# Four more 1024x1024 matrices as three rounded products, other layer norm sums, smaller first loads

## The diff under test

Four phases, `mix_out1`, `branch_a`, `branch_b` and `cross_out`, become split phases; only `conv_out` stays plain. Their inputs get a rounded copy by ScalarE and a low part by VectorE (`low_mixed1`, `low_values`, `low_output`), and their weights the parts that the other split phases have; GpSimd makes both halves of the low parts for `branch_a` 2 and 3, `branch_b`, and the first two chunks of `mix_out1` and `cross_out`. GpSimd also takes over four products of the gated HGRN output. In `branch_a`, `mix_out1` and `cross_out` the first chunk is done with all but the last one or two blocks of the input first (`split_late`). The layer norm's mean is added up by GpSimd during `heads1` for six of eight blocks, and its squares by VectorE for seven. The table is loaded in two parts, and the first squares and the first weights wait for pieces of `h_in`.

```diff
-SPLIT = ("heads1", "mem_v", "up1", ..., "mix_out2", "cross_q", "up2", ...)
+PLAIN = "conv_out"
-    ("mix_out1", 1, (6, 5, 7, 0), (2,) * 4),
+    ("mix_out1", 1, (0, 1, 2, 3), (2,) * 4),
...
# sync: first loads
-            sp.wait_ge(res_in, 64)
-            sp.wait_ge(table_in, 16)
+            sp.wait_ge(res_in[1], 16)
...
+                    if phase == "heads1" and c == 1:
+                        sp.dma_start(table[:, FIRST_W:], a["table"][:, FIRST_W:]).then_inc(rest_in, 16)
# scalar
-            sc.dma_start(table[:, :], a["table"]).then_inc(table_in, 16)
+            sc.dma_start(table[:, 0:FIRST_W], a["table"][:, 0:FIRST_W]).then_inc(table_in, 16)
-            sc.wait_ge(res_in, 64)
             for k in range(KB):
+                if k % 2 == 0:
+                    sc.wait_ge(res_in[k // 2], 16)
                 act_fn(sq[:, k, :], res[:, k, :], ACT.Square, squared)
...
# tensor
+            def split_late(phase, high_x, low_x, width, ready, late):
+                high, low = weight_parts(phase, 0)
+                ...
+                products(high, high_x, range(KB - late), begin=True)
+                products(high, low_x, range(KB - late))
+                wait_low(phase, 0, 0)
+                products(low, high_x, range(KB - late))
+                return lambda: (products(high, high_x, range(KB - late, KB)), products(low, high_x, range(KB - late, KB)),
+                                products(high, low_x, range(KB - late, KB), end=True))
...
-            channel_sum(CONV_BANK, conv, TQ, conv_ready)
-            mem_v(5)
+            pe.wait_ge(conv_added, 1 + KB - 2)
+            pe.matmul(ps[:, CONV_BANK, 0:TQ], ones, rinv[:, 0:TQ], start=True, stop=False)
+            pe.matmul(ps[:, CONV_BANK, 0:TQ], ones, conv[:, KB - 2, :], start=False, stop=False)
+            pe.matmul(ps[:, CONV_BANK, 0:TQ], ones, conv[:, KB - 1, :], start=False, stop=True)\
+              .then_inc(bank_full[CONV_BANK], 1)
             head_sums(lambda j: sq[:, j, 0:TQ], TQ, squared, att_first)
+            mem_v(5)
             pe.wait_ge(centered, KB)
-            channel_sum(CONV_BANK, xT, TQ, squared)
+            pe.wait_ge(summed, SUMS["conv"])
+            pe.matmul(ps[:, CONV_BANK, 0:TQ], ones, xT[:, 0, 0:TQ], start=True, stop=False)
+            pe.wait_ge(squared, n.next(squared, KB))
+            pe.matmul(ps[:, CONV_BANK, 0:TQ], ones, xT[:, KB - 1, 0:TQ], start=False, stop=True)\
+              .then_inc(bank_full[CONV_BANK], 1)
...
-            for t in range(8):
-                tile("mix_out1", 0, t, lambda k: xT[:, k, 0:TQ], TQ, ready=(mixed, 1))
+            last_products = split_late("mix_out1", mixed_high, x_high, TQ,
+                                       lambda k: (x_low_ready, INPUTS["mixed1"] * KB + k), 1)
+            pe.wait_ge(x_low_ready, INPUTS["mixed1"] * KB + KB)
+            last_products()
+            for c in range(1, 4):
+                split_chunk("mix_out1", 0, c, TQ, x_high=mixed_high, x_low=x_high)
...
-            for t in range(8):
-                tile("branch_a", 0, t, lambda k: ya[:, k, :], SEQ, ready=(bank_read[6], ya_first + 1))
-                if t in (1, 3):
-                    head_sums(lambda j: sq[:, 2 * t - 2 + j, 0:SEQ], SEQ, squared)
-            for t in range(8):
-                tile("branch_b", 0, t, lambda k: oh[:, k, :], SEQ, ready=(hgrn_ready, 1))
+            last_products()
+            head_sums(lambda j: sq[:, j, 0:SEQ], SEQ, squared)
+            for c in range(1, 4):
+                split_chunk("branch_a", 0, c, SEQ, x_high=ya_high, x_low=ya_low)
+                if c == 1:
+                    head_sums(lambda j: sq[:, 4 + j, 0:SEQ], SEQ, squared)
+            split_chunk("branch_b", 0, 0, SEQ, first=INPUTS["oh"] * KB, x_high=oh_high, x_low=oh_low)
+            for c in range(1, 4):
+                split_chunk("branch_b", 0, c, SEQ, x_high=oh_high, x_low=oh_low)
...
+            last_products = split_late("cross_out", ox_high, ox_low, SEQ, None, 2)
             hold(pe, bank_read[6], n.now(bank_read[6]))
-            for t in range(8):
-                tile("cross_out", 0, t, lambda k: oX[:, k, :], SEQ)
+            last_products()
+            for c in range(1, 4):
+                split_chunk("cross_out", 0, c, SEQ, x_high=ox_high, x_low=ox_low)
# scalar, around branch_a and branch_b
+            head_roots(0)
+            high_parts("branch_a", 0, 2, STREAM.done("branch_a", 0, 1))
+            high_parts("branch_a", 0, 3, STREAM.done("branch_a", 0, 3))
+            head_roots(1)
+            round_heads(0)
+            high_parts("branch_b", 0, 0, STREAM.done("branch_a", 0, 5))
+            round_heads(1)
+            high_parts("branch_b", 0, 1, STREAM.done("branch_a", 0, 7))
...
# vector
+            add_squares("conv", xT, TQ)
...
+            for h in range(HEADS):
+                ve.wait_ge(x_high_ready, INPUTS["oh"] * KB + h + 1)
+                ve.tensor_tensor(oh_low[:, h, :], oh[:, h, :], oh_high[:, h, :].bitcast(F32), ALU.subtract)\
+                  .then_inc(x_low_ready, 1)
# gpsimd: both() makes the two low halves of a chunk
+                    if c == 4:
+                        gp.wait_ge(conv_ready, i * 2 + (1 + 2))
+                        add_conv(i * 2)
...
+            both("branch_a", 0, 2)
+            for h in range(4):
+                gp.wait_ge(hgrn_scaled, h + 1)
+                gp.tensor_tensor(oh[:, h, :], oh[:, h, :], og[:, h, :], ALU.mult).then_inc(hgrn_gated, 1)
+            both("branch_a", 0, 3)
+            for c in range(4):
+                both("branch_b", 0, c)
```

More of the change, by code:

```diff
@@ L61 @@
     TABLE_W += _w
+FIRST_W = AT["subln_w"]
 PHASES = [
@@ L95 @@
 DOWN_BANK = 4
+VALUE_BANKS = (6, 2)
 class Stream:
@@ L111, in __init__ @@
             self.split_at[name] = split
-            split += iters * len(slots) * (name in SPLIT) + SPARE * (name == "heads2")
+            split += iters * len(slots) * (name != PLAIN)
             chunk += iters * len(slots)
@@ L360, in blocks_kernel @@
         both_eps, both_col = small[:, 9:10], small[:, 16:24]
-        table_in, res_in, mem_in, pos_in, out_sent = (sem(n) for n in ("table_in", "res_in", "mem_in", "pos_in", "out_sent"))
+        table_in, rest_in, mem_in, pos_in, out_sent = (sem(n) for n in ("table_in", "rest_in", "mem_in", "pos_in", "out_sent"))
+        res_in = [sem(f"res_in{k}") for k in range(KB // 2)]
         landed = [sem(f"chunk_landed{s}") for s in range(RING)]
@@ L366, in blocks_kernel @@
         tile_read = [sem(f"tile_read{b}") for b in range(4)]
-        bank_full = {b: sem(f"bank_full{b}") for b in range(2, 8)}
+        bank_full = {b: sem(f"bank_full{b}") for b in range(2, 9)}
         bank_read = {b: sem(f"bank_read{b}") for b in range(2, 8)}
@@ L395, in splits_between @@
         def splits_between(phase, then):
-            if phase in SPLIT:
-                return [(phase, 2, 2, 3), (phase, 3, 4, 5), (then, 0, 6, 7), (then, 1, 8, 8)]
-            return [(then, 0, 4, 5), (then, 1, 6, 7)] if then else []
+            return [(phase, 2, 2, 3), (phase, 3, 4, 5), (then, 0, 6, 7), (then, 1, 8, 8)]
         def low_half(eng, phase, i, c, half):
@@ L415, in _ @@
             for k in range(0, KB, 2):
-                sp.dma_start(res[:, k:k + 2, :], a["h_in"][:, k:k + 2, :]).then_inc(res_in, 16)
-            for s in [*tile_read, *bank_full.values(), *bank_read.values(), probs_ready, level_ready, decay_ready, conv_ready, *act_ready]:
+                sp.dma_start(res[:, k:k + 2, :], a["h_in"][:, k:k + 2, :]).then_inc(res_in[k // 2], 16)
+            for s in [*tile_read, *bank_full.values(), *bank_read.values(), probs_ready, level_ready, decay_ready, conv_ready, conv_added, *act_ready]:
                 sp.sem_inc(s, 1)
@@ L448, in _ @@
                     last[slots[c]] = used(phase, iters - 1, c)
[L449 to L453, removed]
                 if phase == "heads2":
-                    last[X_SLOT] = [(tile_done, done)]
-                    for slot in range(HIGH, RING):
-                        last[slot] = last[slot] + used("heads2", 3, 9)
+                    last[X_SLOT] = [(tile_done, STREAM.done(phase, iters - 1, sum(tiles) - 1))]
             for k in range(0, KB, 2):
@@ L592, in split_raw, with products @@
                 products(high, low_x, last, x_low_ready, end=True)
+            def split_late(phase, high_x, low_x, width, ready, late):
+                high, low = weight_parts(phase, 0)
+                banks = [STREAM.bank(phase, e) for e in range(2)]
+                def products(w, x, ks, begin=False, end=False):
+                    for k in ks:
+                        for e in range(2):
+                            mm = pe.matmul(ps[:, banks[e], 0:width], w[:, k * CW + e * P:k * CW + e * P + P],
+                                           x[:, k, 0:width], start=begin and k == 0, stop=end and k == KB - 1)
+                            if end and k == KB - 1:
+                                mm.then_inc(tile_done, 1)
```

(83 more changed lines are left out.)

94 lines of the change are left out of this document (64 added, 30 removed).

## The program it belongs to

```python
# first block
u = causal_dwconv(glu[:, :1024] * sigmoid(glu[:, 1024:]))          # 31 taps
u = silu(layernorm(u))                                             # mean and variance over channels
y_conv = u @ w_conv_out
m = sigmoid(g_att) * y_att + sigmoid(g_conv) * y_conv
h = h + m @ w_out                                                  # phase "mix_out1"
# ... gated FFN, final norm, then the second block ...
y_a = moba_attention(q_a, k_a, v_a, positions) @ w_br_attn         # phase "branch_a"
y_b = hgrn2(q_b, f_b, i_b, og_b) @ w_br_hgrn                       # phase "branch_b"
h = h + (sigmoid(g_a) * y_a + sigmoid(g_b) * y_b) @ w_out_2        # phase "mix_out2"
h = h + cross_attention(rmsnorm(h), rmsnorm(mem)) @ wo_x           # phases "cross_q", "cross_out"
# ... gated FFN, final norm
```

## Baseline

| | |
|---|---|
| time, median of 3 | 1213.68 us (1213.07 to 1214.39) |
| the profiled execution's own time | 1214.21 us |
| its span in the profile | 1212.4 us |
| TensorE (PE) busy | 1163.6 us, 96% |
| VectorE (DVE) busy | 714.8 us, 59% |
| ScalarE (ACT) busy | 573.9 us, 47% |
| GpSimd (POOL) busy | 577.6 us, 48% |
| chain of waits | PE 75%, DVE 12%, issue 6%, ACT 3% |
| PE idle in front of line 511 (first norm's sum), released by DVE | 12.4 us, once |
| granted TensorE clock, mean | 0.991 |

### Its profile

One profiled execution on the slowest core, in us unless ns is written; L12 is line 12 of the kernel. 1 busy time (PEld: TensorE's weight loads), 2 busy tenths in 40 slices (PEclk: granted clock), 3 DMA queues, 4 the chain that ended last, 5 costly groups with the idle time before them and its releaser, 6 DMA issues.

```text
span 1212.4 us, 24181 instructions
## 1 busy us (share of the span) xinstructions
PE 1163.6 (96%) x8692; PEld 1100.9 (91%) x8692; DVE 714.8 (59%) x1326; ACT 573.9 (47%) x1083; POOL 577.6 (48%) x415
## 2 busy tenths in 40 slices
PE   4999999999989999999999999999999999999997
PEld 4899999998879999998989889898889979999996
DVE  4683847586647777428785757657556524444323
ACT  5645444455146665446545454554414434544432
POOL 3656666670035666545643536264104304566541
PEclk9999999999999999999999999999999999999999
DMA  7424344444323445542433323233335415555541
GB/s 286 170 105 172 137 144 141 166 143 145 139 105 140 174 173 181 201 147 102 170 139 106 138 104 132 110 124 123 133 140 195 154 39 206 183 196 175 195 151 35
DMA packets 26061, 179.38 MB, mean 148 GB/s; under 512 B 2832, under 2 KB 3984, under 8 KB 4496
## 3 DMA queue, kind: packets, MB, share of 16 engines
q1 hardware_dynamic: 25712, 177.29, 41.0%
q10 hardware_dynamic: 288, 1.26, 0.3%
HBM read 177.49 MB, written 1.05 MB: 147 GB/s over the span
## 4 chain that ended last, share of the span: by engine, by line
PE 75%; DVE 12%; issue 6%; ACT 3%; POOL 2%; DMA 1%; DVEq 0%; POOLq 0%; SPq 0%; ACTq 0%
PE ps L536 43%; PE ps L478 10%; PE ps L773 10%; POOL parts L407 1%; PE ps L853 1%; DVE res L1874 1%; DVE ps L1617 1%; PE ps L503 1%; DVE parts L407 1%; PE ps L576 1%; DVE act L1890 1%; DVE branch L1814 1%; PE ps L846 1%; DVE mem_low L1537 1%; PE ps L631 1%
## 5 line engine op out<-in xcount | busy, mean ns | idle before, releaser
L407 POOL TENSOR_TENSOR parts<-ring,parts 128x1024 fp32r<-128x1024 f32 x184 | 452.4, 2467 | 468.1 <-ACT parts L1031 465.1
L536 PE MATMUL ps<-x_high,parts 128*128 128x256 f32 (+2 forms) x3040 | 413.5, 285 | 4.7 <-DVE parts L407 2.4
L536 PEld LDWEIGHTS ps<-x_high,parts 128*128 128x128 f32 x3040 | 383.2, 190 | 15.9 <-issue 11.1
L1031 ACT ACTIVATE parts<-ring 128x1024 fp32r<-128x1024 f32 x296 | 295.9, 1049 | 114.8 <-PE ps L773 66.9
L407 DVE TENSOR_TENSOR parts<-ring,parts 128x1024 fp32r<-128x1024 f32 x112 | 143.5, 1281 | 128.4 <-ACT parts L1031 128.4
L536 PE MATMUL ps<-x_low,parts 128*128 128x256 f32 (+2 forms) x1520 | 215.7, 285 | 0.0
L536 PEld LDWEIGHTS ps<-x_low,parts 128*128 128x128 f32 x1520 | 197.7, 190 | 0.0
L1617 DVE SCALAR_TENSOR_TENSOR ps<-glu,table_sb,ps 128x256 f32<-128x256 f32 x232 | 93.3, 479 | 0.6 <-DVE ps L1617 0.3
L773 PE MATMUL ps<-act_high,parts 128*128 128x256 f32 x704 | 87.8, 279 | 0.0
L773 PEld LDWEIGHTS ps<-act_high,parts 128*128 128x128 f32 x704 | 85.1, 188 | 0.0
L2125 POOL TENSOR_TENSOR sq<-sq 128x256 f32<-128x256 f32 (+1 forms) x18 | 17.2, 957 | 124.1 <-ACT sq L1007 124.0
(11 more groups left out here) (288 smaller groups left out, 1569.3 us busy)
## 6 DMA issues: line engine op xcount, KB each, us to landing
ring<-weights SPq DMA_DIRECT2D x166, 1024.0 KB, 4.8
table_sb<-table ACTq DMA_DIRECT2D x1, 1102.0 KB, 6.0
res<-h_in SPq DMA_DIRECT2D x4, 272.0 KB, 6.1
act<-mem SPq DMA_DIRECT2D x1, 1024.0 KB, 12.8
out<-xT SPq DMA_DIRECT2D x4, 256.0 KB, 2.4
work<-positions ACTq DMA_DIRECT2D x1, 128.0 KB, 4.8
```

The lines of the kernel that those rows point to most:

```text
L407: eng.tensor_tensor(parts[:, LOW - HIGH + p, cols], ring[:, slot, cols], parts[:, p, cols].bitcast(F32), ALU.subtract)\
L536: mm = pe.matmul(out, left(k), right(k), start=step_ == 0 and k == 0, stop=step_ == 2 and k == KB - 1)
L1031: sc.activation(parts[:, p, cols], ring[:, slot, cols], ACT.Copy).then_inc(split_high, 1)
```

## On the chip

About level: a run takes 0.34% less time than it did.

| | before | after |
|---|---|---|
| median of 20 runs | 1214.30 us | 1209.62 us |
| lowest and highest | 1212.48, 1217.15 | 1207.50, 1215.16 |
| ratio | | 0.9966, 95% interval 0.9957 to 0.9975 |
| span of the profiled execution | 1212.4 us | 1207.2 us |
| PE, DVE busy | 1163.6, 714.8 us | 1147.4, 759.0 us |

The kernel is 4.7 us faster, where 24 us were forecast. The page of the kernel after: TensorE's share of the chain falls from 75% to 67%, that of VectorE rises from 12% to 17% and that of GpSimd from 2% to 4%. The first costly group answers to the earlier trace rows: 24 more low halves at the same cost of each.

What follows compares the result with a forecast made beforehand. TensorE, busy for 96% of the span, was taken to bound the kernel wherever the change acts. 1213.7 - 20 (matrices) - 5 (layer norm sums) - 4 (start) + 5 (new waits) = 1190 us, range 1180 to 1204 us.

Steps and rivals of the forecast that it cites:

- 20 us for four matrices: mix_out1, branch_a, branch_b, cross_out: split products cost 22.7 us a matrix against 27.6 in plain fp32, about 4.9 us saved each.
- 5 us for the layer norm sums: Layer norm: three and two matmuls replace eight each, saving about 7 us, less 2 us waiting for VectorE.
- 4 us at the start: Kernel start: h_in loads land some 2 us sooner without the table beside them, and six of eight squares overlap them.
- 5 us of new waits: New split phases: allowance for GpSimd's little slack beside four extra products and for later parts of the next phase.
- GpSimd alone keeps pace: Branches: GpSimd needs 4.9 us for both low halves of a chunk, TensorE 5.7 us, leaving 0.8 us slack.
- the strongest way to the other side: 16 new split chunks: TensorE waits 2.47 us each, 40 us against 29 gained, about 1224 us; slower given 0.06.

## Afterwards

### Why the prediction missed: the preparation of the operands

The forecast was 1190 us, in a range of 1180 to 1204 us, from 1213.7 us less 20 us for four matrices, 5 us for the layer norm sums and 4 us at the start, plus 5 us of new waits. The kernel took 1209.6 us, 4.7 us less than before. The direction was right; the size was off by a factor of five.

**The main cause.** The term that failed is the 5 us for new waits. In the two profiled executions the products, sums and loads that could gain 29 us gave 5.2 us, so 24 us went back. Behind the first norm TensorE waited for other engines for 27.0 us before and 42.9 us after, 16 us more where 5 were allowed; a lower granted clock, which the forecast did not price, took up to 7 us more. By place, 10 us went back in branch_a and branch_b, 10 us in conv_out and mix_out1, and 2.4 us in heads1.

The two branches should have become 10 us shorter and took 58.5 us before and 59.0 us after. The runs put most of that on GpSimd's low weight parts. With twelve of them made on half of their columns, and nothing else changed, the kernel took 1201.8 us, and the branches 51.2 us. With the two phases put back to plain fp32 it took 1207.2 us: as they stand the two split matrices gain nothing, and rather cost 2 us.

**How GpSimd's parts cost it.** The sentence that "GpSimd alone keeps pace" compared 4.9 us of work for a chunk with TensorE's 5.7 us. That average held, as GpSimd was busy for 37 of the 59 us in the branches. It left out what the trace after shows.

- The work of a chunk can't start when GpSimd is free. ScalarE must have rounded the chunk, and ScalarE takes its work in order, behind blocks of the next phase's input that VectorE delivers. In branch_b GpSimd starts a chunk at 900.7 us and the next at 908.2 us, 7.5 us apart, and TensorE waits 0.5 and 1.5 us for parts there.
- GpSimd has an order of its own. At the end of branch_a the last chunk was rounded by 873.6 us, but GpSimd first waited 2.0 us for VectorE and made four products of the gated heads, and began that chunk at 877.5 us; TensorE waited 1.45 us for it. The forecast had named these products, but not their place in the order.
- While GpSimd works on SBUF, an operation of VectorE with both inputs in SBUF stands still: 2.4 to 2.6 us where the same operation takes 0.42 us otherwise, and 1.3 to 1.5 us where GpSimd's operations were made half as long. With GpSimd's work shortened, VectorE was 7.4 us less busy at the same 51 instructions. The Trainium skill, "SBUF — State Buffer", section "SBUF: two separate sides", states it as a lock on a port pair that the two engines share, held for a whole instruction, against VectorE operations "with two SBUF inputs"; the trace agrees, since those that read PSUM keep their 0.42 us.

How much is due to late parts and how much to held VectorE operations is not settled. With the short parts followed by useless work that kept GpSimd as busy as before, 36 us, the kernel took 1204.1 us: 5.5 of the 7.8 us stayed won. VectorE, however, was busy for 40.9 us there, hardly more than the 40.6 us with the short parts alone and far from the 48.0 us of the kernel after. The run clears GpSimd's busy time as such, and neither of the other two.

The rival, that VectorE's own chain with two reciprocals of 6.55 us holds the branches up, got a small share: without the reciprocals the kernel took 1207.3 us, 2.3 us less, and most of the 1.8 us that the branches got shorter is a stretch at half clock that was absent. That chain had no room, though. In the kernel before the last gated head was ready 0.3 us ahead of the first product of branch_b, and the change moves that product forward by a branch_a that should be 5 us shorter.

```profile
889.54 0.43 DVE L2030 TENSOR_TENSOR act<-act 128x256 f32<-128x256 f32 x1
```

```profile
890.28 27.79 PE L478 MATMUL ps<-act,ring 128*128 128x256 f32 x128
```

**The stage that was not looked at.** conv_out and mix_out1 with the norm behind them should have become about 5 us shorter and became 5.0 us longer, 66.6 instead of 61.6 us. The diff puts the weight parts of mix_out1 ahead of the rounding of its input in ScalarE's order. ScalarE so waited until 299.95 us for a load, VectorE for ScalarE, and TensorE for a free bank (3.5 us) and for the input (1.5 us); it then waited 2.2 us for GpSimd's sum of squares, which queues behind low parts. These waits are 7 us more than before, and most of the rest of the 10 us are stretches at half clock (mean granted clock 0.95 in place of 1.00). The prediction had spoken of none of them. With the rounding of two blocks put first, mix_out1 began 4.9 us earlier, but the kernel took 1209.5 us (1204.8 to 1211.6). 2.7 us of waiting stood ahead of mix_out1 even so, for a low part that VectorE made late behind GpSimd. Of the 4.9 us, 1.5 were given back before up1, most of it to a stretch at half clock in the first products, and the rest in the loop over the heads of the second block, which took 308.7 instead of 303.4 us with five stretches at half clock instead of two. With that order and short low parts in all new phases together the kernel took 1198.5 us, with 62.1 us for the stage. So 11 of the nearly 20 us between forecast and measurement are shown to hang on the low parts and that order together, 7.8 of them on the low parts of the branches alone; that kernel leaves half of the low columns out, so it is a measure and no better version.

**The clock.** The mean granted clock fell from 0.991 to 0.985. That is 1.5% of 1207 us against 0.9% of 1212 us lost, 7 us more, if TensorE had work in all of it. These 7 us lie in the places named above and add nothing to the 24. In heads1 the clock shows by itself. Lines are the window in us, PE busy and matmuls, granted clock, DMA share and GB/s, of before and after; the window is the same and the work in it is not quite, as the kernel after is 4.6 us ahead.

```profile
50.00:66.00 16.00, 13.22 (x92) 0.89 0.42 143
```

```profile
50.00:66.00 16.00, 13.23 (x80) 0.79 0.38 132
```

In both, TensorE waits 2.8 us for VectorE and then runs at half clock, for about 3.5 us before and 6.8 us after. From one product around that wait to the same product behind it (49.77 to 68.02 us before, 45.02 to 64.56 us after) the kernel after takes 1.3 us longer. That is about half of the 2.4 us that heads1 lost; further waits of 0.8 us for VectorE, of which before had none, and 0.3 us more for GpSimd are the rest. In the stage of mix_out1 the clock was 1.00 before and 0.95 after, in the branches 1.00 and 0.97. There TensorE had stopped several times just ahead, which the prediction did not price. That the stops cause it is likely but not shown apart: the loop over the heads of the second block had two such stretches in the kernel after and five in the one with the other order of roundings, at the same code there and with four stops of 1.7 us in both.

**What was right.** cross_out is the test of the arithmetic: it alone has its operands ready in time, and fell from 27.5 to 23.1 us, 4.4 us, with a stop of 0.7 us ahead of it gone as well; 4.9 us were forecast. The other two gains came out near their size, in part by luck. The start fell by 4.56 us where 4 were forecast as 2 us from the loads and 2 us from squares that overlap them. The loads alone ended 4.65 us sooner, and the overlap gave nothing: six of the squares left the chain, and four more additions of VectorE took their place. The layer norm stage fell by 5.4 us (from 23.42 to 18.03 us between the first of the last small products and conv_out) where 5 were forecast as 7 us less 2 us of waiting. The sums in the chain fell by 6.5 us, the waiting did not come, and 1.5 us went to the products behind the first sum, which now ran at half clock in its place.

Named as the strongest way to the other side was a GpSimd that falls behind, at 40 us if each of 16 chunks waited out a further half. It was the right engine. But TensorE waited for its parts only 3.5 us in the branches, at three of eight chunks, through the order of work on ScalarE and GpSimd and through VectorE's stalls rather than through GpSimd's own rate.

### What to carry to other kernels

A matrix that needs prepared operands is worth its shorter products only if each engine that prepares them has time at that place, in its own order of work: walk through every engine's queue stage by stage, here ScalarE's between a load and a rounding and GpSimd's between a product and a low part, before counting on a saving from TensorE's rate. Cost GpSimd's work twice, once for GpSimd and once for the VectorE operations on SBUF that will stand still beside it. And a saving in one stage moves the next stage's deadline, so a chain that is just in time in a slow phase, here the gated heads with 0.3 us to spare, becomes the limit.

### What the runs showed of the hardware

- A VectorE operation of 128x256 with two SBUF inputs took 0.42 us alone and up to 2.60 us when it met a GpSimd low half of 2.45 us; with GpSimd operations of half the size it took 1.3 to 1.5 us. At 900.7 to 905.7 us in the kernel after, two GpSimd operations held one operation of VectorE each, and the next ones ran at 0.42 us again.
- The same low half of 128x1024 took 2480 ns on GpSimd in the mean. On VectorE it took 1.22 us where nothing held it (at 918.39 us, for one) and 1350 ns in the mean, a factor of 2.0 and 1.8. The Trainium skill, "GPSIMD Engine Reference", section "3.1 Elementwise — side-by-side cycle accounting", has a ratio of 1.96 for an addition of 2048 columns; the measured ones are near it.
- The granted clock in the loop over the heads of the second block differed between executions of kernels whose code there is the same: 0.99 over 303 us in one, 0.97 over 309 us in another, with 2225 matmuls recorded in both. The clock falls in separate stretches, at half of full clock, that cost 1.7 us each, two in the one and five in the other. Four stops of about 1.7 us stand in both; in the one a stretch follows one of them, in the other all four. A difference of 5 us between two profiles is therefore no proof of an edit's effect without more runs.
